# Odd units of the up projection squared by ScalarE alone

**Profiler page.** One profiled execution on the slowest core, in us unless ns is written; L12 is line 12 of the kernel. 1 busy time (PEld: TensorE's weight loads), 2 busy tenths in 40 slices (PEclk: granted clock), 3 DMA queues, 4 the chain that ended last, 5 costly groups with the idle time before them and its releaser, 6 DMA issues.

```text
span 1200.9 us, 20316 instructions; the slowest of 8 cores (1187.2 to 1200.9 us)
## 1 busy us (share of the span) xinstructions
PE 1040.4 (87%) x6352; PEld 480.3 (40%) x6352; DVE 680.8 (57%) x897; ACT 585.9 (49%) x1064; POOL 403.1 (34%) x431
## 2 busy tenths in 40 slices
PE   1898686899899888789999998896999998969996
PEld 1444233344344433344444443443444443434442
DVE  2336687657965466478696546664666563243301
ACT  3556444465465445456656544446655643263211
POOL 0133343232334455323333445550233553200003
PEclk9999898899999989899999998997999989979999
DMA  9823494868564827933756373462232303924441
GB/s 238 215 54 80 102 197 79 281 121 183 120 131 102 190 69 238 233 128 110 206 135 183 64 183 115 150 230 104 86 127 70 142 29 120 301 112 125 156 141 70
DMA packets 29864, 171.65 MB, mean 143 GB/s; under 512 B 4288, under 2 KB 4288, under 8 KB 16192
## 3 DMA queue, kind: packets, MB, share of 16 engines
q1 hardware_dynamic: 23184, 129.32, 31.4%
q0 software_dynamic: 6576, 41.03, 20.3%
HBM read 173.62 MB, written 37.75 MB: 176 GB/s over the span
## 4 chain that ended last, share of the span: by engine, by line
PE 62%; DVE 14%; DMA 9%; issue 8%; ACT 5%; POOL 1%; DVEq 1%; SPq 1%; POOLq 0%; ACTq 0%
PE pd L485 16%; PE pd L490 15%; PE pd L467 7%; PE pd L456 6%; PE pt L421 4%; DVE RR L725 4%; DMA WS<-w_down 3%; PE pd L475 3%; PE po L435 3%; PE pz L410 3%; DMA WS<-w_gb 2%; PE pd L480 2%; DMA WS<-wbf 2%; PE pd L459 2%; DMA ATB<-x 1%
## 5 line engine op out<-in xcount | busy, mean ns | idle before, releaser
L725 DVE TENSOR_TENSOR_SCAN RR<-pz,RR,MSK 128x512 f32<-128x512 f32 x192 | 235.6, 1269 | 114.0 <-ACT pz L542 112.9
L829 POOL TENSOR_TENSOR AA<-RR 128x1024 bf16<-128x1024 f32 (+3 forms) x160 | 265.4, 1659 | 7.8 <-DVE RR L725 2.4
L485 PE MATMUL pd<-H,WS 128*128 128x512 bf16 x1024 | 237.8, 389 | 9.8 <-ACT H L571 5.2
L490 PE MATMUL pd<-WS,ATB 128*128 128x512 bf16 x1024 | 239.2, 388 | 5.8 <-DMA WS<-w_down 5.8
L542 ACT ACTIVATE pz<-pz 128x512 f32<-128x512 f32 (+3 forms) x320 | 151.4, 514 | 137.1 <-PE pz L410 137.1
L485 PEld LDWEIGHTS pd<-H,WS 128*128 128x128 bf16 x1024 | 98.1, 100 | 131.8 <-issue 24.4
L549 ACT ACTIVATE AS<-pt 128x1024 bf16<-128x1024 bf16 (+3 forms) x160 | 143.9, 899 | 5.4 <-PE pt L421 5.3
L490 PEld LDWEIGHTS pd<-WS,ATB 128*128 128x128 bf16 x1024 | 96.9, 99 | 123.7 <-issue 16.2
L784 DVE TENSOR_TENSOR ATB<-pd,HB 128x512 bf16<-128x512 f32 x128 | 87.2, 687 | 103.4 <-ACT HB L605 98.5
L605 ACT ACTIVATE HB<-pd 128x512 f32<-128x512 f32 x128 | 76.5, 597 | 142.0 <-PE pd L485 126.5
L467 PE MATMUL pd<-HT,WS 128*128 128x512 bf16 x512 | 127.3, 403 | 16.9 <-DMA WS<-w_gb 11.5
(11 more groups left out here) (102 smaller groups left out, 949.7 us busy)
## 6 DMA issues: line engine op xcount, KB each, us to landing
WS<-wbf SPq DMA_DIRECT2D x54, 1024.0 KB, 6.0
wbf<-WS SPq DMA_DIRECT2D x22, 1024.0 KB, 10.1
WS<-wbf SPq DMA_DIRECT2D x20, 768.0 KB, 5.9
WS<-w_up POOLq DMA_DIRECT2D x12, 1024.0 KB, 11.2
WS<-w_down POOLq DMA_DIRECT2D x12, 1024.0 KB, 10.7
WS<-w_gb POOLq DMA_DIRECT2D x12, 768.0 KB, 8.9
X<-x SPq DMA_DIRECT2D x16, 512.0 KB, 9.8
out<-X SPq DMA_DIRECT2D x16, 512.0 KB, 8.4
```

What stands on the lines that cost most here:

```text
L485: i = e.matmul(bank(u), wblk(u, 8 * (a % 4) + k), H2[:, k, :], start=k == 0, stop=k == 7)
L490: i = e.matmul(bank(u), AT[:, 8 * (j % 4) + f, a * 128:(a + 1) * 128], wblk(u, 4 * f, 512), start=j % 4 == 0 and f == 0, stop=j % 4 == 3 a ...
L725: e.tensor_tensor_scan(out=r[:, hd, c0 + 1:513], data0=PZ[(2 * n + hd) % 3][:, c0:512], data1=MSK[:, 0:512 - c0], initial=1.0 if t["diag"] ...
L829: e.tensor_tensor(out=AA[n % 3][:, :, c0:512], in0=r[:, :, c0:512], in1=r[:, :, c0 + 1:513], op=ALU.subtract).then_inc(su_d, 1)
```

**Old kernel.**

| | before |
|---|---|
| time, median of 3 runs | 1200.73 us |
| lowest run | 1200.7 us |
| profiled execution: its own time | 1202.44 us |
| profiled execution: span of the slowest core (core 5) | 1200.9 us |
| spans of the 8 cores | 1187.2 to 1200.9 us |
| TensorE matmul busy | 1040.4 us (87%) |
| VectorE busy | 680.8 us (57%) |
| ScalarE busy | 585.9 us (49%) |
| GpSimd busy | 403.1 us (34%) |
| granted TensorE clock, core 5 | 0.948 |

**Computes.**

```python
# x: (8, 2048, 1024); w_up: (1024, 4096); w_down: (4096, 1024)
h = rmsnorm(x, g_pre_mix)
[u_pool | q | k | v] = h @ w_in
y_pool = multiscale_pool(u_pool) @ w_br_pool
y_sb = stick_breaking_attention(q, k, v) @ w_br_sb
merged = sigmoid(h @ w_gate + b_gate), split in two, times y_pool and y_sb, summed
x = x + rmsnorm(merged @ w_out, g_post_mix)
h2 = rmsnorm(x, g_pre_mlp)
a = jnp.square(jax.nn.relu(jnp.einsum('bsd,df->bsf', h2, w_up)))
ff = jnp.einsum('bsf,fd->bsd', a, w_down)
x = x + rmsnorm(ff, g_post_mlp)
```

**Modification.** For odd `a`, ScalarE follows the relu by a square of `HALF` into `AT`, and VectorE leaves that unit out. The bank of an odd unit comes free on the semaphore of ScalarE's dense work, and an odd relu waits for the square two units back instead of VectorE's product. The down projection waits for both engines.

```diff
--- before.py
+++ after.py
@@ -86,7 +86,7 @@
         BANK[_u] = BANK[(_kind, _p, _i, _j - 1)]
     if _last:
         _nd += 1
-        if _kind in ("BP", "BS", "UP", "O") or (_kind == "DN" and _j == 7):
+        if _kind in ("BP", "BS", "O") or (_kind == "UP" and _i % 2 == 0) or (_kind == "DN" and _j == 7):
             _nv += 1
             FREED[BANK[_u]] = ("v", _nv)
         else:
@@ -485,7 +485,8 @@
                         i = e.matmul(bank(u), wblk(u, 8 * (a % 4) + k), H2[:, k, :], start=k == 0, stop=k == 7)
                 else:
                     if j < 4 and a == 0:
-                        e.wait_ge(dv, VECS[("UP", p, 8 * j + 7, 0)])
+                        e.wait_ge(dv, VECS[("UP", p, 8 * j + 6, 0)])
+                        e.wait_ge(da, ACTS[("UP", p, 8 * j + 7, 0)])
                     for f in range(8):
                         i = e.matmul(bank(u), AT[:, 8 * (j % 4) + f, a * 128:(a + 1) * 128], wblk(u, 4 * f, 512),
                                      start=j % 4 == 0 and f == 0, stop=j % 4 == 3 and f == 7)
@@ -600,9 +601,14 @@
                             square_x1(p, t)
                             root(("x1", 4 * p + t), RX, 4 * p + t, MSX, None, rsx)
                 elif kind == "UP":
-                    if a >= 2:
+                    if a >= 2 and a % 2:
+                        e.wait_ge(da, ACTS[("UP", p, a - 2, 0)])
+                    elif a >= 2:
                         e.wait_ge(dv, VECS[("UP", p, a - 2, 0)])
                     e.activation(HALF[a % 2], bank(u), AF.Relu).then_inc(rel, 1)
+                    if a % 2:
+                        e.wait_ge(rel, RELS[u])
+                        e.activation(AT[:, a, :], HALF[a % 2], AF.Square).then_inc(da, 1)
                 elif kind == "DN" and j == 3:
                     e.activation(FFS[a], bank(u), AF.Copy).then_inc(da, 1)
                     e.wait_ge(da, ACTS[u])
@@ -778,7 +784,7 @@
                         add_out(p, 3)
                         norm_x1(p, 2)
                         norm_x1(p, 3)
-                elif kind == "UP":
+                elif kind == "UP" and a % 2 == 0:
                     e.wait_ge(dmm, DONE[u])
                     e.wait_ge(rel, RELS[u])
                     e.tensor_tensor(out=AT[:, a, :], in0=bank(u), in1=HALF[a % 2], op=ALU.mult).then_inc(dv, 1)
```

**Effect.** The kernel needs nearly the same time, 0.39% less.

The change makes the kernel a little faster: 1198.87 us median (9 runs) against 1202.42 us (9 runs), a ratio of 0.9961 with a 95% interval of 0.9947 to 0.9975. That is 0.39%, or 1202.42 x 0.0039 = 4.7 us (3.0 to 6.4 by the interval). In some runs the cores of one die show a lower granted clock and take longer (two of the nine before, three of the nine after); the medians are of all runs, the ratio leaves these out. The profiled execution took 1196.94 us, its slowest core 1195.4 us (core 7). VectorE is busy 638.5 us where it was 680.8, ScalarE 624.6 where it was 585.9; matmuls on TensorE 1033.8 where they were 1040.4.

What follows compares the result with a forecast made beforehand. TensorE was taken to set the pace; 4 us saved in the first block and 2 in the second, less 3 charged for squares ahead of sigmoids, gave 3 us less: 1198 us, 8 times in 10 between 1186 and 1211.

Steps and rivals of the forecast that it cites:

- first step: Up projections, first three blocks: TensorE sets the pace, working 105.67 of 117, 114.68 of 120 and 89.49 of 90 us.
- last term: Squares on ScalarE stand ahead of sigmoids that the scans already await for 11.9 us: 3 us charged.
- keep up on average: Up projection: an odd unit costs ScalarE 1.2 us and some wait within 3.2 us, so ScalarE and VectorE keep pace.
- eight matmuls of 394 ns: Up projection: a unit takes TensorE about 3.2 us, against a relu of 597 ns and a product of 684 ns.
- TensorE's stalls: First block: 4.3 us ahead of up matmuls, 1.9 ahead of scores; 4 us saved there, 2 in the second block.
- products queued behind pooling and scans: First block: VectorE's queue order causes TensorE's 6.2 us of stalls; ScalarE waits 10.6 us for products, odd relus no longer.
- Nothing was forecast to be won in the fourth block: Fourth block: no attention competes there, so no gain; the third has 0.5 us to give.
- The slower side: First three blocks: 48 squares each delay sigmoids by 0.6 us, adding 29 us, about 1230 us; over 2% slower: chance 0.04.

**Why the prediction was right, and where its steps failed.**

The forecast was 1198 us, 3 us less than before, likeliest within 2%. Measured were 0.39% or 4.7 us less (1202.42 to 1198.87 us, ratio 0.9961, interval 0.9947 to 0.9975). That the forecast time came within 1 us of the measured one is partly luck: it was counted from 1200.73 us, the time of the kernel before as then known, and its first step and its last term, below, were wrong.

The main cause, shown by splitting the change in two: VectorE is the limit of the kernel for part of the first two blocks' up projections, about units 4 to 20, where the pooling of later blocks stands among its scans and products. There, in the first block, it worked 42.90 of 46.25 us and never waited for another engine. With the odd units below 20 of these two blocks alone moved to ScalarE (20 of 64), the first block's up projection fell by 4.2 us and the second's by 1.7. With the other 44 units alone, neither became shorter, and the first became 0.6 us longer. A second sign that TensorE was not the limit: over the cores of the kernel before, its granted clock in the first block's up projection lay between 0.96 and 1.00, and the stretch took the same time on seven of the eight.

- "Where the change acts, TensorE sets the pace", and ScalarE and VectorE "keep up on average". This is the step that failed. It was read from shares over windows of 90 to 120 us, which took in the down projection and the units after the pooling. VectorE's 82.77 of 117 us average over parts as different as 93% (42.90 of 46.25 us) and 62% (16.77 of 26.98 us). The Trainium skill, in Perfetto Trace Analysis, Optimization Strategy, says that a kernel can have several regimes, with another most-contended engine in each; this trace agrees, with those two numbers.
- An up unit was taken as eight matmuls of 394 ns, 3.2 us, against which the two engines were found fast enough. The matmuls overlap, and eight in a row took 1.89 us, as the row behind this point shows (core 5 of the kernel before, start and duration). So the time in which VectorE had to keep up was shorter than was reckoned: between units 4 and 20 it had 42.90 us of work for 16 units, 2.7 us each; TensorE, with the attention's matmuls, had 39.49 us, 2.5 each.

```profile
303.45 1.89 PE L485 MATMUL pd<-H,WS 128*128 128x512 bf16 x8 [0.21 <-DVE ATB L784]
```

- Of TensorE's stalls, read as 6.2 us in the first block, 4 us were taken as saved there and 2 us in the second block. The sizes were near: 4.2 and 1.7 us with the 20 units alone. The gain did come as less waiting of TensorE for products: 6.0 us before and 2.4 after at full clock. The reason given, products queued behind pooling and scans, was right only in that VectorE's queue was full; the place of a product in it was not what counted. With the pooling put behind the products, so that the latest of them started 4.1 us after its relu had started instead of 7.2, the kernel took 1.06% longer (0.33% to 1.78%). Nor was it that odd relus wait less: with a third relu buffer the first block's up projection stayed at its length, and the second's became 0.6 us shorter. It is VectorE's time. With unit 11 of the first block alone moved, that stretch became 0.6 us shorter (five of eight cores); with that unit alone left where it was, it was 0.75 us longer than with the whole change. A product takes 0.69 us.
- Eight products fewer gave 4.0 us between units 4 and 20, not 8 x 0.69 = 5.5. In the rows behind this point the scan starts 0.61 us after the product ahead of it, before the product's 0.69 us are over. By that eight products are worth, as an estimate, 8 x 0.61 = 4.9 us of VectorE's busy time; that fell by 4.65 us, and VectorE's idle time rose from 3.35 to 4.03 us. In the second block, eight fewer gave 1.7 us only: TensorE, busy 36.31 of 36.86 us after, is the limit there.

```profile
302.61 0.69 DVE L784 TENSOR_TENSOR ATB<-pd,HB 128x512 bf16<-128x512 f32 x1 [0.24 <-DVE OT L695]
303.22 2.33 DVE L725 TENSOR_TENSOR_SCAN RR<-pz,MSK 128x512 f32<-128x512 f32 x2
```

- Nothing was forecast to be won in the fourth block, and at most 0.5 us in the third. The fourth stayed (54.2 and 54.3 us); the third lost 0.6 us. There VectorE's scans wait 13.7 us for sigmoids on ScalarE, where they waited 1.5, and TensorE's scores wait 0.5 us for a scan, where they waited for none: the squares do stand ahead of the sigmoids.
- "I charge 3 us" for squares that stand ahead of sigmoids. This is the term that was mis-sized. It was taken from 11.9 us in which the first block's scans waited for sigmoids, of which only 0.3 us lie within the up projection, where the squares are. The loss is 0.6 us in the third block and 0.6 us after unit 20 of the first, about 1.2 us, since most of the scans' wait did not reach TensorE. With that, the sum is 3.6 + 1.7 - 0.6 = 4.7 us, the first block's 3.6 being 4.2 less 0.6.
- The slower side, in which all 48 squares of three blocks delay sigmoids and 29 us come on, was not seen: 13.7 us of waits in the third block came to 0.6 us.

**What to carry to other kernels.**

Cut a stage where its work changes before asking which engine limits it: an engine that is busy for 71% of a stage (VectorE's 82.77 of 117 us here) can be the limit in part of it, and the mark of it is that it waits for no other engine there. Here, work taken from it there gave back about its own time (0.6 to 0.75 us for a product of 0.69 us), until the next engine limited; the same work taken away elsewhere gave nothing and still cost the engine that took it. The mean duration of a pipelined instruction is not its pace: eight matmuls, with a mean of 394 ns, took 1.89 us together. Moving work within the queue of such an engine can cost time, since a filler that stood ahead of a wait no longer fills it. Here it would do to move 20 of the 64 units; with these alone, the first block's up projection was 0.6 us shorter than with all 64. Of the kernel's time that is not shown: its ratio to the kernel before was 0.9972, with an interval of 0.9910 to 1.0034.

**What the runs showed of the hardware.**

The same pooling add of 128x527 elements took 0.71 us on VectorE where it ran alone and 2.37 us beside GpSimd's subtraction. Two adds of the kernel before (core 5), and GpSimd's subtraction beside the second (start, duration):

```profile
301.66 0.71 DVE L695 TENSOR_TENSOR OT<-ATB 128x527 f32<-128x527 f32 x1
...
314.46 2.37 DVE L695 TENSOR_TENSOR OT<-ATB 128x527 f32<-128x527 f32 x1
```

```profile
314.38 1.89 POOL L829 TENSOR_TENSOR AA<-RR 128x1024 bf16<-128x1024 f32 x1
```

No GpSimd instruction ran during the first. The second started 0.08 us after the subtraction and ended 0.56 us after it. The Trainium skill, in SBUF — State Buffer, Who interferes with whom, says that a VectorE instruction with two inputs in SBUF and a GpSimd instruction that reads SBUF exclude each other; these rows agree. A copy of the pooling shows the same spread, 1.78 us where it started 0.14 us after such a subtraction and 0.15 us alone:

```profile
299.50 1.78 DVE L692 COPY ATB<-UH 128x16 f32<-128x16 f32 x1
...
313.93 0.15 DVE L692 COPY ATB<-UH 128x16 f32<-128x16 f32 x1
```

```profile
299.36 1.89 POOL L829 TENSOR_TENSOR AA<-RR 128x1024 bf16<-128x1024 f32 x1
```

Between units 4 and 20 such collisions change places with the order of instructions and nearly cancel: with the change the copy took 0.15 us and the add behind it 2.37.

The granted clock does not explain the gain. On core 5 of the kernel before, TensorE idled 3.28 us until 309.67 us, and from 310.9 to 314.3 us its granted clock was 0.50, the lower of its two levels, 1.2 GHz; on core 0 it ran at 2.4 GHz throughout, and the first block's up projection took the same 83.4 us. Those 3.4 us on core 5, and the whole stretch on core 0, from the first relu to the start of the last:

```profile
310.90:314.30 3.40, 3.40 (x10) 1.22 (x8) 3.24 (x5) 1.82 (x3) 0.10 (x1) 0.50 1.05 219
...
268.48:351.90 83.42, 73.10 (x476) 33.38 (x475) 68.41 (x83) 45.70 (x82) 27.70 (x35) 1.00 0.68 144
```
